# Sample rows third in the order of output tiles, logits with tokens on partitions, and early back weights held until the first gathered rows

## The diff under test

Tiles of the output projection, the norm, the transposes and the row stores go in the order 0, 1, 4, 2, 3. The logits of a tile are formed with tokens on partitions, all five tiles into one bank that is kept out of the rotation until the last one is written; the copy to `lgT` and the transposes back are gone. The side-input transposes and project(0) come before the last tile's transposes, project(1) and project(2) before the rank matmuls. SyncE issues the early back down weights after the first gather has landed. The first gather takes its indices straight from `slots`, without the copy to `seat`.

```diff
@@ -76,7 +76,10 @@
 HALF = TOK // 2
-EARLY_PP = 2
+MIX_ORDER = (0, 1, 4, 2, 3)
+MIX_AT = {t: n for n, t in enumerate(MIX_ORDER)}
+LOGIT_BANK = 4
+PLP_AT = (4, 1, 2, 3, 0)
...
+        return [("pp", t, 0), ("pp", t, 1)]
+
     late = [None] * 3
-    for t in range(TILES + 1):
-        if t < TILES:
-            late += [("wo", t, 0)] + [("x1", t - 1, a) for a in range(2) if t > 1] + [("wo", t, 1)]
-            late += [("x1", 0, a) for a in range(2) if t == 1]
-        else:
-            late += [("x1", t - 1, 0), ("x1", t - 1, 1)]
-        if t > 0:
-            late += [("logT", t - 1)]
-    late += [("logit",)] + [("pT", t) for t in range(TILES)]
-    late += [("pp", t, n) for t in range(EARLY_PP) for n in range(2)] + [("rank",)]
-    late += [("pp", t, n) for t in range(EARLY_PP, TILES - 1) for n in range(2)] + [("seat",)]
-    late += [("pp", TILES - 1, n) for n in range(2)]
+    late += [("wo", 0, 0), ("wo", 0, 1), ("wo", 1, 0), ("wo", 1, 1), ("wo", 4, 0), ("wo", 4, 1), ("logit",)]
+    late += turn(0) + [("wo", 2, 0)] + turn(1) + [("wo", 2, 1)] + turn(4) + [("wo", 3, 0), ("wo", 3, 1)] + turn(2)
+    late += [("pT", t) for t in range(TILES)] + project(0) + turn(3)
+    late += project(1) + project(2) + [("rank",)] + project(3) + [("seat",)] + project(4)
     late += [("x2", 0, 0), ("x2", 0, 1)]
     for t in range(TILES):
         late += [("pg", t, 0)] + [("x2", t + 1, a) for a in range(2) if t + 1 < TILES] + [("pg", t, 1)]
     where, used = {}, [0] * 8
-
-    for n, key in enumerate(keys + late, 7):
-
+    n, held = 7, False
+    for key in keys + late:
+        if key == ("logit",):
+            held, b = True, LOGIT_BANK
+        else:
+            if held and n % 8 == LOGIT_BANK:
+                n += 1
+            b = n % 8
+            n += 1
         if key is not None:
-            where[key] = (n % 8, used[n % 8])
-            used[n % 8] += 1
+            where[key] = (b, used[b])
+            used[b] += 1
+        if key == ("x1", MIX_ORDER[-1], 1):
+            held = False
     return where, used
...
@@ -141,7 +150,7 @@
 ROOTS = ["conv"] + [("att", i) for i in range(4)] + ["ret", "samp"]
-ROOTS += [("ln1", t) for t in range(TILES)] + [("ln2", t) for t in range(TILES)]
+ROOTS += [("ln1", t) for t in MIX_ORDER] + [("ln2", t) for t in range(TILES)]
 ROOT_AT = {k: n for n, k in enumerate(ROOTS)}
...
@@ -645,23 +653,24 @@
                     early("gate", n, 0)
                 for n in range(2):
                     early("up", n, 1)
-                key = ("wo", 4, 0)
+                key = ("wo", 3, 0)
                 hold(full[use(key)], taken(l, key) + 1)
                 for n in range(2):
                     early("up", n, 0)
-                key = ("wo", 4, 1)
+                key = ("wo", 3, 1)
                 hold(full[use(key)], taken(l, key) + 1)
                 for n in range(2):
                     early("down", n, 0)
-                key = ("pp", 4, 1)
-                hold(full[use(key)], taken(l, key) + 1)
-                for n in range(2):
-                    early("down", n, 1)
-
                 hold(routed, l + 1)
                 base = e.value_load(ctl[0:1, 0:1], min_val=0, max_val=MAXROUND * (DEPTH - 1))
                 mid = e.value_load(ctl[0:1, 1:2], min_val=MINROUND - 1, max_val=MAXROUND - 1)
+                key = ("pp", 4, 1)
+                hold(full[use(key)], taken(l, key) + 1)
+                hold(xe_full, 16 * (base + 1))
+                for n in range(2):
+                    early("down", n, 1)
+
                 def entry(table, k, lo, hi):
                     return e.value_load(ctl[0:1, bass.ds(2 + table * MAXROUND + k, 1)], min_val=lo, max_val=hi)
...
@@ -755,12 +764,16 @@
                     pl.tensor_copy(seat[:], slots[:, bass.ds(k, 1)])
                     pl.drain()
+                    rows_at(seat[:])
+
+                def rows_at(seat):
+
                     pl.indirect_dma_start(out=xe, out_offset=None, in_=xd,
-                                          in_offset=bass.IndirectOffsetOnAxis(ap=seat[:], axis=0)).then_inc(xe_full, 16)
+                                          in_offset=bass.IndirectOffsetOnAxis(ap=seat, axis=0)).then_inc(xe_full, 16)
                 pl.wait_ge(x1_out, 16 * TILES * (l + 1))
                 pl.sem_inc(pool_pass, 1)
-                rows_of(0)
+                rows_at(slots[:, 0:1])
                 pl.wait_ge(routed, l + 1)
                 pl.sem_inc(pool_pass, 1)
...
@@ -814,7 +827,7 @@
                 pe.wait_ge(free[use(key)], taken(l, key) + 1 + 1)
             def turn_tile(l, name, ready, t):
-                pe.wait_ge(ready, TILES * l + t + 1)
+                pe.wait_ge(ready, TILES * l + (MIX_AT[t] if name == "x1" else t) + 1)
                 for s in range(2):
                     key = (name, t, s)
                     room(l, key)
...
@@ -1079,12 +1092,14 @@
                 def logits(t):
                     for s in range(2):
                         turned(l, ("x1", t, s))
-                    key = ("logT", t)
-                    room(l, key)
+                    key = ("logit",)
+                    if t == MIX_ORDER[0]:
+                        room(l, key)
                     pe.sem_inc(pe_pass, 1)
                     for kc in range(KC):
-                        m = pe.matmul(B(key)[0:NE, 0:ROWS[t]], w_rt[:, kc, :], xT[:, kc, span(t)], start=kc == 0, stop=kc == KC - 1)
-                    m.then_inc(full[use(key)], 1)
+                        m = pe.matmul(B(key)[0:ROWS[t], NE * t:NE * t + NE], xT[:, kc, span(t)], w_rt[:, kc, :], start=kc == 0, stop=kc == KC - 1)
+                    if t == MIX_ORDER[-1]:
+                        m.then_inc(full[use(key)], 1)
                 def product(t, n):
                     key = ("wo", t, n)
@@ -1132,26 +1147,7 @@
                 pe.transpose(bank[4][:, 0:P], so[:, 0, :], ident[:]).then_inc(soT_full, 1)
                 pe.wait_ge(soT_done, l + 1)
                 product(1, 1)
-                turn_tile(l, "x1", x1_ready, 0)
-                logits(0)
-                for t in range(2, TILES):
-                    product(t, 0)
-                    turn_tile(l, "x1", x1_ready, t - 1)
-                    product(t, 1)
-                    logits(t - 1)
-                turn_tile(l, "x1", x1_ready, TILES - 1)
-                logits(TILES - 1)
-
-
-                turned(l, ("logT", TILES - 1))
-                room(l, ("logit",))
-                pe.sem_inc(pe_pass, 1)
-                for t in range(TILES):
-                    m = pe.transpose(B(("logit",))[0:ROWS[t], NE * t:NE * t + NE], lgT[:, span(t)], ident[0:NE, 0:NE])
-                m.then_inc(full[use(("logit",))], 1)
-
-                pe.wait_ge(ple_in, 16 * 3 * (l + 1))
-                for t in range(TILES):
+                def turn_prow(t):
                     key = ("pT", t)
                     room(l, key)
                     if t == 4:
@@ -1159,6 +1155,7 @@
                     for s in range(2):
                         m = pe.transpose(B(key)[:, s * ROWS[t]:(s + 1) * ROWS[t]], prow[0:ROWS[t], t, s * P:(s + 1) * P], ident[0:ROWS[t], 0:ROWS[t]])
                     m.then_inc(full[use(key)], 1)
+
                 def project(t):
                     turned(l, ("pT", t))
                     for n in range(2):
@@ -1167,8 +1164,29 @@
                         for s in range(2):
                             m = pe.matmul(B(key)[0:ROWS[t], :], pleT[:, s, span(t)], wp[:, s, n * 512:(n + 1) * 512], start=s == 0, stop=s == 1)
                         m.then_inc(full[use(key)], 1)
-                for t in range(EARLY_PP):
-                    project(t)
+
+                product(4, 0)
+                product(4, 1)
+                turn_tile(l, "x1", x1_ready, 0)
+                product(2, 0)
+                logits(0)
+                turn_tile(l, "x1", x1_ready, 1)
+                product(2, 1)
+                logits(1)
+                turn_tile(l, "x1", x1_ready, 4)
+                product(3, 0)
+                logits(4)
+                product(3, 1)
+                turn_tile(l, "x1", x1_ready, 2)
+                pe.wait_ge(ple_in, 16 * 3 * (l + 1))
+                for t in range(TILES):
+                    turn_prow(t)
+                logits(2)
+                project(0)
+                turn_tile(l, "x1", x1_ready, 3)
+                logits(3)
+                project(1)
+                project(2)
                 pe.wait_ge(assigned, l + 1)
                 key = ("rank",)
@@ -1178,8 +1196,7 @@
                 pe.matmul(B(key)[:, 0:n], ones[:], before_tile[:, 0:n], start=False, stop=True)
                 m = pe.matmul(B(key)[:, n:n + NE], ones[:], before_tile[:, n:n + NE], start=True, stop=True)
                 m.then_inc(full[use(key)], 1)
-                for t in range(EARLY_PP, TILES - 1):
-                    project(t)
+                project(3)
                 key = ("seat",)
                 room(l, key)
```

(55 more changed lines are left out.)

## What the kernel has to compute

```python
def channel_block(x, mix, p_l, ln1_g, ln1_b, w_router, b_router, ...):
    x = layer_norm(ALPHA * x + mix, ln1_g, ln1_b)
    f = moe(x, w_router, b_router, w_exp_gate, w_exp_up, w_exp_down)
    x = layer_norm(ALPHA * x + f, ln2_g, ln2_b)
    return x + jax.nn.sigmoid(x @ w_ple_gate + b_ple_gate) * (p_l @ w_ple_proj)

def moe(x, w_router, b_router, w_exp_gate, w_exp_up, w_exp_down):
    scores = softmax(x @ w_router + b_router).reshape(N, N_GROUPS, EXPERTS_PER_GROUP)
    # best group by the sum of its top 2, then the top 2 experts inside it, weights normalised
    for e in range(N_EXPERTS):
        h = jax.nn.silu(x @ w_exp_gate[e]) * (x @ w_exp_up[e])
        y = y + gates[:, e:e + 1] * (h @ w_exp_down[e])
```

## Baseline

| what | value |
|---|---|
| time before, median of 3 | 1624.95 us (1623.72 to 1625.80) |
| profiled execution: its own time, its span | 1625.21 us, 1623.4 us |
| PE, PEld, DVE, ACT, POOL busy | 89%, 47%, 36%, 17%, 6% of the span |
| PE on the expert matmuls L1226 and L1227 | 358.4 and 359.4 us, about 600 ns each |
| DMA moved | 326.42 MB, mean 201 GB/s |
| one sample product (L803), first of layer one | from 363.44 to 365.59 us |
| longest waits of PE, 335 to 460 us | 8.9 us (gather), 7.9 us in two (tile's norm) |
| gather wait of PE in layer two | 8.2 us |

### Its profile

One profiled execution on the slowest core, in us unless ns is written; L12 is line 12 of the kernel. 1 busy time (PEld: TensorE's weight loads), 2 busy tenths in 40 slices (PEclk: granted clock), 3 DMA queues, 4 the chain that ended last, 5 costly groups with the idle time before them and its releaser, 6 DMA issues.

```text
span 1623.4 us, 20926 instructions
## 1 busy us (share of the span) xinstructions
PE 1441.7 (89%) x6908; PEld 759.4 (47%) x6908; DVE 582.2 (36%) x1173; ACT 272.4 (17%) x664; POOL 95.9 (6%) x135
## 2 busy tenths in 40 slices
PE   7999997997799999975979999989978999978688
PEld 3786455554344444322447854555443444423234
DVE  5095854336111011005611958553351110101056
ACT  2101243102100000000121013431121000100012
POOL 1100001000100000003000000010000000000110
PEclk9999998998899999997989999989988999999889
DMA  8532101333399989995031321024333789999921
GB/s 286 213 131 82 40 14 63 154 151 121 136 374 389 367 311 392 427 420 201 1 120 66 119 81 52 7 86 156 130 119 135 282 317 347 427 427 426 340 77 55
DMA packets 81957, 326.42 MB, mean 201 GB/s; under 512 B 12668, under 2 KB 15156, under 8 KB 56540
## 3 DMA queue, kind: packets, MB, share of 16 engines
q1 hardware_dynamic: 67636, 278.53, 44.6%
q0 software_dynamic: 9136, 29.16, 4.8%
q10 hardware_dynamic: 5112, 17.80, 2.7%
HBM read 429.25 MB, written 30.19 MB: 283 GB/s over the span
## 4 chain that ended last, share of the span: by engine, by line
issue 49%; PE 36%; DMA 8%; POOL 3%; DVE 2%; ACT 1%; SPq 0%; DVEq 0%; POOLq 0%; ACTq 0%
PE psum L1226 18%; PE psum L1253 8%; DMA region<-in_w_exp_up_dram 5%; PE psum L1287 4%; POOL rr L723 2%; PE psum L1207 2%; PE psum L1227 1%; DMA xT<-mixed_rows,seat 1%; PE psum L1168 1%; DMA bias_sample_rows<-bias_rows 1%; ACT xT L1494 1%; PE psum L1254 1%; DMA x<-in_x_prompt_dram 1%; DMA region<-in_w_exp_down_dram 1%; POOL region L782 1%
## 5 line engine op out<-in xcount | busy, mean ns | idle before, releaser
L1226 PE MATMUL psum<-ring,xT 128*64 128x512 f32 x800 | 358.4, 600 | 26.4 <-ACT xT L1494 12.4
L1227 PE MATMUL psum<-region,xT 128*64 128x512 f32 x800 | 359.4, 602 | 0.0
L1226 PEld LDWEIGHTS psum<-ring,xT 128*64 128x64 f32 x800 | 107.8, 138 | 231.7 <-issue 231.6
L1253 PE MATMUL psum<-ring,region 128*64 128x512 f32 x400 | 178.3, 597 | 12.1 <-DMA region<-in_w_exp_down_dram 5.6
L1254 PE MATMUL psum<-region 128*64 128x512 f32 x400 | 178.5, 598 | 0.0
L879 PE MATMUL psum<-xT,ring 128*128 128x272 f32 x768 | 176.5, 393 | 0.0
L879 PEld LDWEIGHTS psum<-xT,ring 128*128 128x128 f32 x768 | 145.8, 190 | 30.1
L2026 DVE COPY region<-psum 128x512 f32<-128x512 f32 x25 | 17.3, 691 | 349.1 <-PE psum L1254 349.1
L938 PE MATMUL psum<-ring,xT 128*128 128x512 f32 (+1 forms) x288 | 135.9, 616 | 7.2 <-DVE region L1682 7.2
L1287 PE MATMUL psum<-ring,xT 128*128 128x512 f32 x256 | 115.6, 609 | 1.5 <-issue 1.5
L1253 PEld LDWEIGHTS psum<-ring,region 128*64 128x64 f32 x400 | 54.5, 138 | 117.2 <-issue 117.1
(11 more groups left out here) (264 smaller groups left out, 1535.2 us busy)
## 6 DMA issues: line engine op xcount, KB each, us to landing
region<-in_w_exp_gate_dram SPq DMA_DIRECT2D x54, 1024.0 KB
ring<-in_w_exp_gate_dram SPq DMA_DIRECT2D x54, 1024.0 KB
region<-in_w_exp_up_dram SPq DMA_DIRECT2D x54, 1024.0 KB
ring<-in_w_exp_up_dram SPq DMA_DIRECT2D x54, 1024.0 KB
ring<-in_w_exp_down_dram SPq DMA_DIRECT2D x54, 1024.0 KB
region<-in_w_exp_down_dram SPq DMA_DIRECT2D x54, 1024.0 KB
ring<-in_w_in_dram SPq DMA_DIRECT2D x24, 1024.0 KB, 9.0
expert_results<-region ACTq DMA_DIRECT2D x25, 512.0 KB
```

Of the source, the lines that this page charges most:

```text
L1226: pe.matmul(bank[b][front, :], xeT[:, kc, front], ring[:, BLOCK_SLOT[u], kc % 4, :], start=kc == 0, stop=kc == KC - 1)
L1227: m = pe.matmul(bank[b][last, :], xeT[:, kc, last], back[:, UNIT_ROOM[u], kc % 4, :], start=kc == 0, stop=kc == KC - 1)
L1253: pe.matmul(bank[5 + half][front, :], hT[:, 2 * n + q, front], ring[:, BLOCK_SLOT[u], 2 * q + half, :], start=n + q == 0, stop=n + q == 2)
```

## Forecast, written ahead of the run

No bandwidth but one serial chain per layer, from the last output tile through router and gather to the expert matmuls, sets the time. 3.5 + 0.4 + 4.5 + 1 + 1 = 10.4 us per layer, 20.8 for two: 1604 us, range 1597 to 1613.

## On the chip

The kernel now needs 1.5% less time.

The changed kernel takes 1602.99 us (median of 4, 1600.21 to 1606.83) beside 1625.38 us for the kernel before on the same chip: ratio 0.9854, 95% interval 0.9832 to 0.9877. The forecast was 1604.

What follows compares the result with a forecast made beforehand.

Steps and rivals of the forecast that it cites:

- the router's term: Stretch from the last output tile to the router's start: router starts at about 379.8 us, 3.5 us earlier per layer.
- the terms behind it: After the router's start, per layer: rank matmul 0.4 us, held down weights 4.5, dropped seat copy 1, earlier clock 1.
- Its two parts for the slip: Sample tile third: its products (about 4.3 us) and transposes and logits (about 2) push tile 3's sum to 367.3 us.
- The gather's term: First gather of expert rows: holding back the 2 MB of down weights that share its DMA engines saves 4.5 us.
- The seat copy: Ahead of the first gather's issue: dropping the copy of its indices saves 1 us per layer.
- The rank matmuls: Between router and seats: the rank matmul no longer queues behind projections, saving 0.4 us per layer.
- The earlier clock: TensorE: a shorter idle spell should let it leave its half clock earlier, saving 1 us per layer.
- The shift into the later rounds: Later DMA-bound expert rounds: they start from TensorE's pace and should shift whole.
- The way to a slower time that the prediction named: project(0) and bank rotation delay tile 3's transposes, later expert weights lengthen both layers' DMA-bound end: about 1630 us; slower 0.04.

## Afterwards

### Why the prediction was right

The forecast was 1604 us (range 1597 to 1613) and the time is 1602.99 us. The direction, the size and the path (last tile, router, gather, first expert rows) were right. The shares of the two parts were not, and the gather's gain was put down to the wrong edit. That the sum came out so close is in part luck: the router's term was 2.4 us per layer too small, and the terms behind it were 1.5 us too large together.

**Main cause.** The time falls because the reordered stage ahead of the router shortens two stretches in each layer. With the order of tiles, the logits' form and the moved side-input work alone (down weights and gather as in the kernel before) the kernel took 1603.29 us, ratio 0.985 (0.9821 to 0.988) to the kernel before: the whole gain of the full change. In its trace the router's logits come 6.5 us earlier in layer one and 5.6 in layer two; the wait of 5.47 us for the sample tile's norm, which stood behind tile 3's, is gone. From the router to the first gate matmul it takes 3.7 and 4.0 us less, because the gather of the first expert rows lands after 4.5 and 4.4 us and no longer after 9.0 and 8.9. Another 1.6 us come from the later rounds of layer one.

**The router's term was mis-sized: 3.5 us said, 6.9 and 5.6 measured.** The prediction let tile 3's residual sum slip from 362.01 to 367.3 us and its transposes stand behind the side-input work until 376. Its two parts for the slip, 4.3 us of sample products and 2 of transposes and logits, make 6.3 and not the 5.3 that it used. Measured were 3.6 and 1.2 us, and the sum slipped to 365.3. The transposes came at 372.5: TensorE was kept busy, its granted clock stayed at 1.00 from 360 to 376 us, and the ten side-input transposes took 1.27 us and not the 2.32 of the kernel before, where the granted clock was 0.50 from 383 to 386 us. From the transposes to the router the estimate (3.8 us) was right (3.9). So part of what the reordering removes is idling of TensorE, and with it work at the lower clock. In layer two this went less well: eight matmuls of tile 3's output product took 5.40 us and not 3.70, and the stage was 1.7 us longer. Of the router's gain the logits' form is the smaller part: alone on the kernel before it brought 2.65 us per layer at the router and about 4 us in all (1623.51 beside 1627.37 us). 1.0 of the 2.65 comes from the dropped copy and transposes, the rest from a clock that did not fall at the transposes and the product behind them. How much of the remainder is the sample tile's place and how much the side-input work moved ahead was not measured apart.

**The gather's term was credited to the wrong edit.** The prediction said that holding the down weights back saves 4.5 us per layer. The gather did fall from 9.0 to 4.6 us, and on the kernel before the two gather edits alone are worth 7 us by the medians (1620.06 beside 1627.23; ratio 0.9949, 0.9929 to 0.9969). But with the tiles reordered and the down weights issued without waiting for the gather, it lands after 4.5 and 4.4 us too. With the hold (SyncE's wait for the gather) alone taken out of the changed kernel the time was 1605.55 us beside 1603.69, with overlapping intervals. SyncE issues the down weights when the last projection is done; before, that was 0.2 us behind the gather's issue (0.8 in layer two), and with the tiles reordered it is 2.8 us behind (2.1 in layer two). The projection starts as far ahead of the gather as before, but its eight matmuls take 6.25 and 4.96 us and not 3.62, in layer one at a granted clock of 0.60. That they were slower is measured; why is not shown by itself. TensorE had idled 3.04 us for VectorE ahead of the seats, but the last projection of the changed kernel took 3.62 us in one layer and 5.00 in the other. No run without the hold and with the tiles reordered had a fast last projection, so it is open whether the gather would be slow again there. An estimate of a collision holds only while both sides keep their places, and the first half of this change moved one of them. The Trainium skill ("DMA: Bandwidth & Descriptors", section "Issuing engines are not separate DMA queues") says that DMAs started by different engines run on the same 16 engines and interleave; the traces agree: 9.0 us for the gather issued with 2 MB of loads, 4.6 us alone.

**The seat copy: 1 us said, 1.9 us saved at the gather's issue in layer one (1.4 in layer two), nothing of it seen in the time.** The gather is issued 1.25 us behind the seat indices (`slots`) and no longer 3.12, since the copy of them is gone. Yet putting the copy back together with the early down weights left the time where it was (1603.29 beside 1603.69 us). In layer one the rows then landed 0.7 us before TensorE came to them.

**A wait that the prediction did not have.** TensorE's first gate matmul needs a count that SyncE gives only with its own first gate load, even when that load moves nothing. SyncE stands behind the gather, issues the down weights, and comes to the gate load 4.3 us after them (401.65 to 405.97 us); the matmul idled 3.34 us. Before, this was hidden: SyncE issued it at 411.70, the gather landed at 414.89. Moving the down weights behind the gate and up loads removed that wait in layer one, and the kernel still took 1602.62 us (1603.69 with the change as it is): TensorE came to the gathered rows late instead, at 404.45 us, from a last projection at the lower clock. The gather, the last projection and SyncE's path have nearly the same length, so shortening one of them did not pay.

**The rank matmuls: 0.4 us said, nothing found.** From the router's start to the copy of the ranks there were 11.48 us before and 11.46 after. TensorE no longer is late for them, but it has idled 3.04 us, and the first two take 0.71 us and not 0.34.

**The earlier clock: 1 us said,** 0.7 us in layer one and nothing in layer two, by the first round's length (16.35 to 15.65 and 16.72 to 16.71 us).

**The shift into the later rounds held.** The expert rounds moved whole: layer two's second round starts 23.4 us earlier, and the span ends 23.1 us earlier. The held down weights cost nothing there. The way to a slower time that the prediction named, tile 3's transposes held up, did occur, but for the 1.3 us between the norm's end (371.2) and 372.5, not for more.

Together 10.4 us per layer were said and 11.6 measured (23.1 us of span over two layers). By terms, as means of the two layers: router 6.3 and not 3.9 (with the rank matmuls), the stretch behind it 4.7 and not 5.5, the clock 0.35 and not 1, and 0.35 in the later rounds of layer one, where nothing was said.

### What to carry to other kernels

Where the last tile of a stage releases a serial chain, put the odd small tile in the middle, where its norm is hidden behind other tiles' matmuls, and keep side work to fill TensorE while the last tile is normalised. Price what is moved with the duration that it has in its new place: on TensorE it differs by the granted clock. When two edits act on one stretch, the second one's price has to be read again from the trace with the first one in it; here two edits worth 7 us on the kernel before added nothing measurable behind the first ones.

### What the runs showed of the hardware

The same kind of idle time leaves TensorE's clock high in one run and low in another: tile 3's eight transposes took 1.81 us behind 2.47 us of idling in the kernel before and 1.09 us behind 2.42 us with the logits' form changed. The last projection, eight matmuls, took 3.62, 4.89 and 6.25 us in layer one of three kernels. The granted clock was 0.60 over the stretch of the slowest one and 1.00 over that of the fastest.

The clock also fell where the profile shows no idling. In layer two of the changed kernel TensorE was busy without a gap from 1143 to 1147 us, with sixteen logits matmuls and eight transposes of the sample rows, and the eight matmuls from 1145.79 on took 5.40 us; the granted clock was 0.79 from 1147 to 1155 us. In layer one the same eight took 3.70 us. In another execution of the same kernel it was layer one that had the 5.40 us. The Trainium skill ("TensorE: Matmul & The Clock Gate", "Part 1: The HAM clock gate") says that the clock is throttled by default and released by activity, at 1.2 or 2.4 GHz. The traces agree in part: 16 us that TensorE was busy for 15.1, from 360 to 376 us, were granted 1.00, and 380 to 390 us of the kernel before, behind 5.47 us of idling, 0.56; the fall at 1147 us came without idling ahead of it.

A conditional transfer costs the issuing engine its time: SyncE's two gate issues for one half stand 0.4 us apart (405.58 and 405.97 us). Between the end of the down weights' issue (402.70) and the first of them lie 2.9 us, and in the code four register loads. Where two more register loads stand in that place, with the down weights as in the kernel before, it is 4.4 us (402.70 to 407.13). So two loads cost about 1.5 us; that the first four account for all of the 2.9 was read from the code and not measured by itself.
